# Carry by groups, C as weights, q ahead of gates 2 and 3 in a mixer-and-experts block

**Trace summary.** How to read it: one execution, slowest core, us unless ns; L and a number is a source line. 1 busy time by engine, 2 the same in 40 slices (tenths; PEclk the granted TensorE clock), 3 DMA queues, 4 the chain that set the end, 5 groups by cost and what they waited for, 6 DMA issues and landing times.

```text
span 665.1 us, 6438 instructions; the slowest of 8 cores (659.2 to 665.1 us)
## 1 busy us (share of the span) xinstructions
PE 524.4 (79%) x2016; PEld 268.9 (40%) x2016; DVE 458.9 (69%) x1173; ACT 164.0 (25%) x372; POOL 194.6 (29%) x186
## 2 busy tenths in 40 slices
PE   3999998999989998895967757648758648758764
PEld 1474675554545458842423323213323213223221
DVE  3979989779799866379385386385395395395344
ACT  3975732001132012132021021021021021021112
POOL 0136100001591004142732433433433323424300
PEclk9999999999987999896977787897788897788899
DMA  8997493559975686999999999999999999999994
GB/s 229 323 310 235 137 266 129 143 151 274 323 231 171 207 299 205 310 342 339 339 341 334 341 334 341 331 346 341 338 338 337 339 345 335 339 339 338 331 346 148
DMA packets 34738, 191.90 MB, mean 289 GB/s; under 512 B 3984, under 2 KB 4240, under 8 KB 17424
## 3 DMA queue, kind: packets, MB, share of 16 engines
q0 software_dynamic: 18432, 134.23, 59.3%
q1 hardware_dynamic: 15696, 56.52, 27.6%
q10 hardware_dynamic: 576, 0.74, 0.5%
HBM read 190.95 MB, written 0.52 MB: 288 GB/s over the span
## 4 chain that ended last, share of the span: by engine, by line
PE 36%; DMA 25%; DVE 22%; issue 11%; ACT 3%; POOL 1%; SPq 1%; POOLq 0%; DVEq 0%; ACTq 0%
DMA rows<-in_experts,idx 21%; PE main L953 10%; PE main L911 6%; PE main L913 6%; PE main L912 6%; PE main L1140 5%; DVE junk L1591 3%; DMA stage<-in_weights 2%; DMA x_rows<-in_x_rows 1%; DVE match L1577 1%; DVE wf L1233 1%; DVE match L1578 1%; DVE chosen L1579 1%; PE misc L1148 1%; DVE apart L1233 1%
## 5 line engine op out<-in xcount | busy, mean ns | idle before, releaser
L953 PE MATMUL main<-rows,diag 128*128 128x512 f32 x508 | 261.9, 677 | 110.4 <-ACT diag L724 110.3
L1591 DVE CUSTOM_DVE_ANT_0 junk<-rows,x_expert 128x1024 f32<-128x1024 f32 x128 | 154.1, 1225 | 122.7 <-DMA rows<-in_experts,idx 122.3
L953 PEld LDWEIGHTS main<-rows,diag 128*128 128x128 f32 x508 | 108.3, 218 | 263.9 <-ACT diag L724 132.5
L697 POOL DMA_INDIRECT rows<-in_experts,idx x128 | 141.2, 1103 | 245.4 <-PE main L953 186.6
L911 PE MATMUL main<-w,x_turned 128*128 128x512 bf16 (+1 forms) x192 | 67.5, 351 | 13.6 <-DVE w L1229 10.9
L885 ACT ACTIVATE gel<-hid 128x4 f32<-128x4 f32 (+2 forms) x37 | 7.7, 207 | 245.3 <-DVE hid L1591 245.3
L913 PE MATMUL main<-w,x_turned 128*128 128x512 bf16 (+1 forms) x192 | 67.3, 351 | 0.0
L912 PE MATMUL main<-w,x_turned 128*128 128x512 bf16 (+1 forms) x192 | 67.3, 351 | 0.0
L1233 DVE TENSOR_TENSOR wf<-wf 128x1024 bf16<-128x1024 f32 x44 | 56.3, 1352 | 0.4
L724 ACT ACTIVATE diag<-con,fac 128x128 f32<-128x128 f32 x127 | 41.2, 392 | 8.3 <-DVE fac L1192 8.3
L636 POOL TENSOR_SCALAR stat<-stat 128x1 f32<-128x1 f32 (+2 forms) x11 | 9.6, 869 | 93.0 <-ACT x_rows L743 46.9
(11 more groups left out here) (338 smaller groups left out, 627.6 us busy)
## 6 DMA issues: line engine op xcount, KB each, us to landing
wf<-in_weights SPq DMA_DIRECT2D x44, 512.0 KB, 8.6
wf<-in_weights SPq DMA_DIRECT2D x4, 2048.0 KB, 10.2
stage<-in_weights SPq DMA_DIRECT2D x20, 256.0 KB, 10.7
x_turned<-in_x_turned SPq DMA_DIRECT2D x8, 512.0 KB, 9.1
x_rows<-in_x_rows SPq DMA_DIRECT2D x8, 512.0 KB, 9.8
more_stage<-in_weights SPq DMA_DIRECT2D x12, 256.0 KB, 11.2
apart<-in_weights SPq DMA_DIRECT2D x4, 512.0 KB, 8.6
rows<-in_experts,idx POOLq DMA_INDIRECT x128, 21.9
```

The costliest lines, as they stand in the source:

```text
L697: pool.indirect_dma_start(buf[n % NBUF][:, :], None, ins["experts"], bass.IndirectOffsetOnAxis(idx[:, n:n + 1], 0)).then_inc(got[n % NBUF] ...
L953: mm = pe.matmul(sum_ps[j][:, :], diag[:, n % 8, :], buf[n % NBUF][:, D + j * HALF:D + (j + 1) * HALF], start=False, stop=n == LAST - 1)
L1591: dve.tensor_tensor_reduce(junk[:, n % 2, :], buf[n % NBUF][:, 0:D], xe[:, :], 1.0, 0.0, ALU.mult, ALU.add, hid[:, n:n + 1]).then_inc(dott ...
```

**Timings so far.**

| what | value |
|---|---|
| median of 3 runs | 666.81 us (665.88 to 667.62) |
| the profiled execution, its own time | 666.85 us |
| its span on the slowest core | 665.1 us |
| PE busy | 524.4 us, 79% |
| DVE busy | 458.9 us, 69% |
| ACT busy | 164.0 us, 25% |
| POOL busy | 194.6 us, 29% |
| DMA, 320 to 665 us | 0.96 busy, 330 GB/s |

**Reference program.**

```python
n = rms_norm(h, norm_mix)
q_r, k_r, v_r, g_r, u_s5, q_m, gates = split(n @ w_in)     # 512, 512, 512, 512, 256, 256, 3 * 1024
q_r, k_r = rope(q_r, positions), rope(k_r, positions) * 128 ** -0.5
ret = retention(q_r, k_r, v_r)                 # 4 heads, state per head 128 x 128, decay per head
ret = ret * rsqrt(mean(ret * ret) + eps) * silu(g_r)       # mean per head
# S5: 16 groups of 16 channels, 64 complex states per group
x[t] = lam * x[t - 1] + Bbar u[t]
y = Re(C x) + d * u_s5 ; y = gelu(y) ; lin, gate = split(y @ w_glu) ; ssm = lin * sigmoid(gate)
mattn = softmax(q_m k_m^T * 64 ** -0.5) v_m    # 4 heads of 64, 256 memory tokens
merged = sum over the three branches of sigmoid(gate_b) * (branch_b @ w_branch_b)
h = h + merged @ w_out
# experts: 8 heads, product keys 128 x 128, the best 16 of each head
h = h + sum over 8 * 16 of gelu(xn . u_exp[i]) * softmax_weight[i] * v_exp[i]
out = rms_norm(h, norm_final)
```

**Patch.** The `gm` products are made for each of two 64-state groups with its own 16 channels, instead of both groups against all 32, so that the table (`mtab`) and VectorE's sums over it are half as wide; a packed copy of B (`near`) is loaded and scaled for it. The product with C takes C as the weights and the states as the moving operand; its result stands with channels on partitions, and the step `yturn` (two transposes and a copy) and GpSimd's `skip` fall away, the latter replaced by two small multiplications on VectorE. The second half of the unturning moves from GpSimd to VectorE, right ahead of the attention scores. The sums of squares of the retention output move from VectorE to ScalarE, and factors are folded into neighbours. The core's own v is projected right behind its own k; q comes ahead of gates 2 and 3, and gate 3 behind the retention scores. The units of weights get other slots, and the first gathers other buffers.

```diff
--- before
+++ after
-SLOT = [0, 1, 2, 3, 6, 3, 5, 4, 2, 0, 3, 5, 4, 2, 1, 0, 3, 5, 4, 2]
+SLOT = [0, 1, 2, 3, 6, 3, 5, 4, 2, 0, 1, 3, 5, 2, 4, 0, 1, 3, 5, 2]
...
-    ("v", 5), ("v", 6), ("u", 5), ("u", 6), ("lturn", 2), ("lturn", 3), ("k", 5), ("k", 6), ("u", 7), ("gm", 0), ("gm", 1), ("uturn",),
-    ("gate", 0), ("gm", 2), ("gm", 3), ("gm", 4), ("k", 7), ("gm", 5), ("gate", 1), ("gm", 6), ("gm", 7), ("bu", 0), ("gate", 2), ("gate", 3),
-    ("q", 7), ("bu", 1), ("state", 5), ("state", 6), ("qkturn", 1), ("v", 7), ("qkturn", 0), ("ascore", 0), ("ascore", 1), ("score",),
-    ("g", 7), ("aturn", 0), ("aturn", 1), ("mix",), ("amix",), ("gate", 4), ("rturn",), ("y",), ("gate", 5), ("yturn",),
-    ("br", 0, 2), ("glu",), ("br", 0, 1), ("br", 1, 2), ("br", 1, 1), ("br", 0, 0), ("br", 1, 0), ("gturn", 0), ("gturn", 1), ("out_half", 0),
-    ("out_half", 1), ("out", 0), ("out", 1), ("hturn", 0), ("hturn", 1), ("wq", 0), ("score2", 0), ("wq", 1), ("score2", 1), ("wq", 2),
+    ("lturn", 2), ("lturn", 3), ("v", 5), ("u", 5), ("v", 6), ("u", 6), ("k", 5), ("u", 7), ("k", 6), ("state", 5), ("gm", 0), ("gm", 1),
+    ("uturn",), ("state", 6), ("gate", 0), ("gm", 2), ("gm", 3), ("gm", 4), ("k", 7), ("v", 7), ("gm", 5), ("gate", 1), ("gm", 6), ("gm", 7),
+    ("bu", 0), ("q", 7), ("bu", 1), ("gate", 2), ("qkturn", 1), ("qkturn", 0), ("ascore", 0), ("ascore", 1), ("score",), ("gate", 3), ("g", 7),
+    ("aturn", 0), ("aturn", 1), ("mix",), ("amix",), ("gate", 4), ("rturn",), ("y",), ("gate", 5), ("br", 0, 2), ("glu",), ("br", 0, 1),
+    ("br", 0, 0), ("br", 1, 2), ("br", 1, 1), ("gturn", 0), ("br", 1, 0), ("out_half", 0), ("gturn", 1), ("out_half", 1), ("out", 0), ("out", 1), ("hturn", 0), ("hturn", 1), ("wq", 0), ("score2", 0), ("wq", 1), ("score2", 1), ("wq", 2),
...
-    ("x", 5), ("own_low",), ("s5", 4), ("k", 4), ("mk",), *low(("gate", 0), 0, 4), ("mtab", 0), ("x", 6), ("mtab", 1), ("mtab", 2),
-    *low(("gate", 1), 0, 4), ("cs", 7), *low(("gate", 2), 0, 2), ("x", 7), ("k", 5), ("k", 6), *low(("gate", 2), 2, 4),
-    *low(("gate", 3), 0, 1), ("uturn",), ("gm", 0), ("gm", 1), ("gm", 2), ("gm", 3), *low(("gate", 3), 1, 3), ("k", 7),
-    *low(("gate", 3), 3, 4), *low("q", 0, 1), ("gm", 4), ("gm", 5), ("gm", 6), ("gm", 7), ("carry",), *low("q", 1, 3), ("scan", 0),
-    *low("q", 3, 4), *low("g", 0, 1), ("q", 7), ("scan", 1), ("ascore", 0), ("ascore", 1), ("score",), ("anorm",), *low("g", 1, 4),
-    *low(("gate", 4), 0, 4), ("g", 7), ("mix",), ("amix",), ("retained",), *low(("gate", 5), 0, 3), ("rturn",),
-    *low(("gate", 5), 3, 4), ("y",), *low(("br", 0), 0, 4), *low(("br", 1), 0, 4), ("glu",), ("br", 0, 2), ("br", 0, 1),
-    ("br", 1, 2), *low(("out", 0), 0, 1), ("br", 1, 1), ("br", 0, 0), ("br", 1, 0), ("gturn", 0), *low(("out", 0), 1, 2), *low(("out", 1), 0, 1),
-    ("gturn", 1), *low(("out", 1), 1, 2), *low(("out", 0), 2, 4), *low(("out", 1), 2, 4), ("out", 0), ("out", 1), ("hturn", 0),
+    ("x", 5), ("own_low",), ("s5", 4), ("k", 4), ("mk",), *low(("gate", 0), 0, 4), ("mtab", 0), ("mtab", 1), ("x", 6), ("mtab", 2),
+    *low(("gate", 1), 0, 4), ("x", 7), ("cs", 7), *low(("gate", 2), 0, 4), ("k", 5), *low(("gate", 3), 0, 4), ("k", 6), ("uturn",),
+    ("gm", 0), ("gm", 1), *low("q", 0, 4), ("gm", 2), ("gm", 3), ("gm", 4), ("k", 7), ("gm", 5), *low("g", 0, 3), ("gm", 6), ("gm", 7),
+    ("carry",), *low("g", 3, 4), ("scan", 0), ("q", 7), ("scan", 1), ("unturn", 1), ("ascore", 0), ("ascore", 1), ("score",), *low(("gate", 4), 0, 1),
+    ("anorm",), *low(("gate", 4), 1, 4), ("g", 7), *low(("gate", 5), 0, 1), ("mix",), ("amix",), ("retained",), *low(("gate", 5), 1, 4),
...
-    ("unturn", 0, 1), ("unturn", 1, 0), ("unturn", 1, 1), ("mix",), ("skip",), ("hnorm",), ("sel", 0),
+    ("unturn", 0, 1), ("mix",), ("hnorm",), ("sel", 0),
...
-BUF_SLOT = (1, 0, 3, 5, 4, 2)
+BUF_SLOT = (4, 0, 1, 3, 5, 2)
...
-    mtab = at("m", 0, "mtab", [P, 2, ST, HB, GW])
+    mtab = at("m", 0, "mtab", [P, 2, ST, HB, GN])
+    near = at("m", 12288, "near", [P, 2, ST, GN])
+    b_near = at("m", 13312, "b_near", [P, 2 * ST * GN])
...
+            elif k == "mix":
+                by_pe(act, s)
+                for hd in range(RH):
+                    cols = slice(RD * hd, RD * hd + RD)
+                    i = act.activation(s_t[:, cols], bank(s)[:, cols], ACT.Square, scale=col("qfac", hd), accum_out=ret_ss[:, hd:hd + 1])
+                i.then_inc(ret_sq, 1)
...
-                act.activation(gy[:, :], gy[:, :], ACT.Gelu_apprx_tanh).then_inc(gelu_done, 1)
-            elif k == "yturn":
-                by_pe(act, s)
-                act.activation(gy_t[:, :, :].rearrange("p a b -> p (a b)"), bank(s)[:, 0:SW], ACT.Copy).then_inc(misc_out["act"], 1)
+                act.activation(gy_t[:, :, :], gy[:, :, :], ACT.Gelu_apprx_tanh).then_inc(gelu_done, 1)
...
-                    mm = pe.matmul(ps[:, 224 * c:224 * (c + 1)].rearrange("p (b n) -> p b n", b=HB), tile(lam[:, c, :], st),
-                                   u_all[:, :, GW * st:GW * (st + 1)], start=True, stop=True)
+                    for g in range(2):
+                        rows = slice(P // 2 * g, P // 2 * (g + 1))
+                        mm = pe.matmul(ps[rows, CARRIED * c:CARRIED * (c + 1)].rearrange("p (b n) -> p b n", b=HB), tile(lam[:, c, :], st)[:, rows],
+                                       u_all[:, :, GW * st + GN * g:GW * st + GN * (g + 1)], start=True, stop=True)
...
-                for st in range(ST):
+                for ct in range(2):
                     for c in range(2):
-                        a, _ = CONST["c"]
-                        cst = con[:, a + GW * (ST * c + st):a + GW * (ST * c + st + 1)]
-                        mm = pe.matmul(ps[:, GW * st:GW * (st + 1)], tile(ws[:, st // 4, c, :], st % 4), cst, start=c == 0, stop=c == 1)
+                        for i in range(4):
+                            a = CONST["c"][0] + GW * (ST * c + 4 * ct + i)
+                            mm = pe.matmul(ps[GW * i:GW * (i + 1), P * ct:P * (ct + 1)], con[:, a:a + GW], tile(ws[:, ct, c, :], i),
+                                           start=c == 0, stop=c == 1, skip_group_check=True)
                 mm.then_inc(misc_full, 1)
-            elif k == "yturn":
-                pe.wait_ge(gelu_done, 1)
-                turn(s, [tile(gy, i) for i in range(2)])
             elif k == "glu":
                 ps = free(s)
...
-                wide = [P, ST, HB, GW]
+                wide = [P, ST, HB, GN]
                 lp = [lpow[:, c, :, :].unsqueeze(3).to_broadcast(wide) for c in range(2)]
-                bb = [bbar[:, c, :, :].unsqueeze(2).to_broadcast(wide) for c in range(2)]
...
+                    ts(skip[:, ct, :], bank(s)[:, ct * P:(ct + 1) * P], col("d", ct), None, ALU.mult)
...
+            elif k == "unturn":
+
+                ct = s[1]
+                c, sn = (etab[:, i, 4 * ct:4 * ct + 4, :].rearrange("p a b -> p (a b)") for i in range(2))
+                wr, wi = ws[:, ct, 0, :], ws[:, ct, 1, :]
+                t0, t1, t2 = (t[:, :] for t in prod[0:3])
+                tt(t0, wr, c, ALU.mult)
+                tt(t1, wi, sn, ALU.mult)
+                link(tt(t2, wr, sn, ALU.mult))
+                tt(wr, t0, t1, ALU.subtract)
+                link(tt(wi, wi, c, ALU.mult))
+                tt(wi, wi, t2, ALU.add).then_inc(x_ready, 1)
...
-                heads = lambda a: a.rearrange("p (h d) -> p h d", h=RH)
-                wide = [P, RH, RD]
-                out_done(s, tt(heads(ret[:, :]), heads(bank(s)), col("qfac").unsqueeze(2).to_broadcast(wide), ALU.mult))
+                dve.wait_ge(ret_sq, 1)
+                out_done(s, tt(ret[:, :], bank(s), gg[:, :], ALU.mult))
                 read_out(dve, s)
-                link(tt(s_t[:, :], ret[:, :], ret[:, :], ALU.mult))
-                dve.tensor_reduce(ret_ss, heads(s_t[:, :]), AX.X, ALU.add).then_inc(ret_sq, 1)
...
-                link(dve.tensor_reduce(mx[:, part], bank(s).rearrange("p (h m) -> p h m", h=2), AX.X, ALU.max))
-                ts(nb[:, part], mx[:, part], -MD ** -0.5, None, ALU.mult).then_inc(max_ready, 1)
+                dve.tensor_reduce(nb[:, part], bank(s).rearrange("p (h m) -> p h m", h=2), AX.X, ALU.max, negate=True).then_inc(max_ready, 1)
...
-                dve.wait_ge(yd_ready, 1)
-                out_done(s, tt(gy[:, :], gy[:, :], bank(s)[:, 0:SW], ALU.add))
+                out_done(s, tt(gy[:, :, :], skip[:, :, :], bank(s)[:, 0:SW].rearrange("p (a t) -> p a t", a=2), ALU.add))
```

More of the change, by code:

```diff
@@ L41 @@
 GW = 32
+GN = GW // 2
+CARRIED = 7 * GN
 SW = 256
@@ L76 @@
 CON_COLS = constant_columns()
+CON_KEPT = CONST["b_near"][0]
 CON_FIRST = CONST["ident"][0]
@@ new lines @@
+    ("gm", 0), ("gm", 1), *low("q", 0, 4), ("gm", 2), ("gm", 3), ("gm", 4), ("k", 7), ("gm", 5), *low("g", 0, 3), ("gm", 6), ("gm", 7),
+    ("carry",), *low("g", 3, 4), ("scan", 0), ("q", 7), ("scan", 1), ("unturn", 1), ("ascore", 0), ("ascore", 1), ("score",), *low(("gate", 4), 0, 1),
```

(74 more changed lines are left out.)

24 lines of the change are left out of this document (8 added, 16 removed).

**After the run.** Run time went down by 1.2%.

The changed kernel takes 658.15 us (median of 4 runs) against 667.21 us before: the ratio is 0.9883, 95% interval 0.9853 to 0.9914, so it is faster, by 9.06 us between the medians and by 5.7 to 9.8 us by the interval. Three of the four runs lie between 657.75 and 658.53 us, the fourth took 662.40 us. The profiled execution took 658.53 us, with a span of 656.5 us on its slowest core.

The account below looks back on a forecast made before the run. The prediction took TensorE to bound the stretch from about 130 to 245 us, VectorE close behind. Its terms, 4.0 + 1.3 + 0.5 + 1.0 = 6.8 us off the path, gave 660.0 us, range 655.0 to 666.0 us.

Parts of the forecast that it names:

- That TensorE sets the pace: From about 130 to 245 us TensorE, its list nearly always full, sets the pace, with VectorE running close behind.
- The 4.0 us for the gap near 186 us and the low clock behind it: At 180 to 190 us, TensorE's 2.9 us wait for a low half and 1.1 us of low clock mostly go.
- gates 2 and 3 as filling: TensorE gets gates 2 and 3 as work for the stretch of its 2.9 us gap, so the gap should mostly go.
- 1.3 us for the product with C: The product with C on TensorE takes 3 us or less instead of 4.3 us, with half as much weight to load.
- 0.5 us for the transposes: The transposes of yturn, about 0.5 us, go.
- 1.0 us for the clock: Behind the product with C, perhaps half of the low-clock time goes too, 1 us.
- That VectorE's relief would only make room: VectorE's savings and its added unturning fall in the stretch TensorE now bridges; none is counted in the 6.8 us.
- 5 us off the carry sums: VectorE is relieved of about 5 us in the carry sums, half of 10.6 us.
- 2 us off the norm: VectorE is relieved of some 2 us in the retention norm.
- 4.1 us of unturning: VectorE is given 4.1 us of unturning, six times 688 ns.
- The hand-on to the end: Gathers behind the late part move data at a nearly constant rate, so its gain reaches the end almost whole.
- The way to the other side: Unturning ahead of the scores makes VectorE the bound; TensorE waits 4 to 5 us: 671 us, 9% chance of slower.

**Why the size was right and most of the reasons were not.**

**The main cause.** VectorE's queue between the retention scores and the output product sets the time of the late part, and the change took work out of it. Making three quarters of the low halves of g's weights ahead of the scores, in time that VectorE spent waiting for q's projection (3.8 us before), was worth 4.7 us with the old order of TensorE, on top of the new product with C and the narrower carry (666.07 to 661.39 us). Put back behind the scores in the changed kernel, they cost 3.4 us (658.15 to 661.55 us). The sums of squares on ScalarE in place of three VectorE operations of 0.69 us are worth 2.25 us between the medians (660.40 to 658.15 us). These two are the larger part of the 9 us. The new product with C, worth nothing alone, adds up to 3.6 us once they are in (661.78 us with the old one put back).

**That TensorE sets the pace** was the step that failed. TensorE looked full at 5.00 of 5 us in most windows, and a busy TensorE was read as a bounding one; VectorE's 4.65 and 4.75 of 5 us was read as running close behind. Cutting TensorE's work by about 3 us at the product with C left the time at 667.64 us, and cutting the carry as well gave 666.07 us, against 666.97 us before in the same session: TensorE's saving turned into a wait for VectorE, on the slowest core 3.6 us for the merged branches where it had been 1.3 us. The Trainium skill, in Trainium Kernel Development and Optimization under Best Practices, warns that matmul busy time is a bad measure of how close a kernel is to its limit; the traces agree: from 190 to 225 us before the change TensorE was at 5.00 of 5 us with its weight loads busy for only 20.1 of the 35 us, and about 3 us of its work could go there without a gain.

**The 4.0 us for the gap near 186 us and the low clock behind it.** The gap did go, on all cores, and the term's size was near the 3.4 to 4.7 us measured for what removed it. But the reason given, gates 2 and 3 as filling, was wrong in the main. With the old TensorE order and only the three low halves moved, the waits for low halves fell from 3.7 to 1.1 us; with the new order and the three moved back, they were 4.6 us. What TensorE waited for was g's low halves, and filling ahead of g doesn't bring them sooner. What the low clock itself cost stays open: before the change each of the eight cores fell below 1.00 somewhere between 180 and 240 us, after it none did, and the kernel with the new order and the three low halves moved back shows one low stretch at 180 to 192 us on every core.

**The 1.3 us for the product with C, 0.5 us for the transposes and 1.0 us for the clock.** The product itself was mis-sized: its 32 passes start within 0.8 us in place of 3.9 us, 3 us less and not 1.3; each load of its weights fell from 192 to 110 ns. Whether the saving lies on the path depends on VectorE. In the old order it was worth 0 us; in the new one, putting the old form back costs 3.6 us, part of which is a wait of VectorE for the skip term (4.8 us on the slowest core, of which the late load of d accounts for about 3.5 and the longer product for about 1.3). The low clock behind the product isn't the product's alone: with the old order and the new product it came back behind the next wait, at 0.58 from 224 to 232 us, and with the new order and the old product it stayed at 1.00 on five of eight cores.

**That VectorE's relief would only make room.** The forecast set the 5 us off the carry sums and the 2 us off the norm against 4.1 us of unturning and gave the balance no value. The carry sums were mis-sized (10.6 to 6.8 us, 3.8 us less and not 5). Where the work stands decides. The carry sums lie ahead of the scores, where VectorE waits for TensorE anyway (on the slowest core 3.8 us for q's projection before, 5.1 us for the carry products in the changed kernel), and with the narrower carry alone the kernel took 664.88 us, an interval of 0.993 to 1.004 that leaves open whether it helps. The narrower carry also takes work from TensorE, which the forecast's sum left out: 24 of its passes took 1.30 us where 12 of the old ones took 2.27 us. The norm lies behind the scores and counts in full. The unturning on VectorE made no difference to the time: with it on GpSimd the kernel took 658.50 us, the scores 4.5 us earlier and the stretch behind them 4.2 us longer.

**The hand-on to the end.** This held. The query products begin 7.5 us earlier in the median of the cores, the last gather is issued 8.65 us earlier, and the kernel is 9.06 us shorter.

**The way to the other side**, VectorE as the bound by the unturning ahead of the scores, named the right engine, but the delay had a counterweight: the unturning does hold the scores back by 4.5 us (179.55 us with it on GpSimd), yet they come at 184.05 us against 183.5 us before, and behind them VectorE's queue got shorter.

The terms added to 6.8 us of the 9.06 measured. That the sum came near is partly luck: a term for TensorE's filling stood where one for VectorE's order belongs, and the norm's 2.25 us was left out. From the kernel with the new product, the narrower carry and g's low halves moved ahead (661.39 us) to the changed one (658.15 us) 3.2 us remain. If the norm's 2.25 us hold there too, about 1 us is left for q ahead of the gates, the slots, the buffers and the unturning together. These weren't tried one by one, and the parts don't simply add up: the product with C was worth nothing in the old order and up to 3.6 us in the new one.

**What to carry to other kernels.**

Before pricing a cut on a busy engine, look at what the other engine of the pair waits for in the same stretch: here VectorE had only short waits behind the scores (1.7 us at most on the slowest core before the change) and a single one of 3.8 us ahead of them, and work moved across that point was worth about its length: three operations of 1.35 us gave 3.4 to 4.7 us. When an engine's in-order list holds steps that feed a later product, ask which of them could already run while it idles; moving three operations gave 4.7 us, on top of two cuts that had given 0.9 us, where the whole change gave 9. And a part tested alone can be worth nothing before another part is in, so the parts are best tested in both directions, added to the old kernel and taken out of the new one.

**What the runs showed of the hardware.**

Matmuls whose outputs lie in different groups of 32 output partitions run beside each other: the 32 float32 passes of the product with C last 273 ns each and start within 0.8 us; before the change they lasted 276 ns and started within 3.9 us, each on all 128 output partitions. With two groups of 64 output partitions, 24 passes of the carry stood on the chain of waits with 1.30 us, where 12 passes on all 128 output partitions, with twice the columns, had 2.27 us. The Trainium skill, in TensorEngine Tiling (Array Packing) under Key Properties, says that different tiles can load weights and multiply in parallel; both rows agree.

GpSimd and VectorE can hold each other up in float32 tensor operations. The same GpSimd subtraction of 128x512 took 1.27 us in the first half of the unturning before the change and 9.77 us in the second, where it began 0.1 us behind a row of seven low halves on VectorE and ended 1.1 us behind them:

```profile
185.44 9.77 POOL L673 TENSOR_TENSOR ws<-scan_tmp,scan_tmp 128x512 f32<-128x512 f32 x1
```

```profile
185.34 8.77 DVE L1233 TENSOR_TENSOR wf<-wf 128x1024 bf16<-128x1024 f32 x7
```

VectorE lost nothing there (8.77 us for seven, and 8.85 us for seven in the changed kernel with GpSimd idle). In the run with only the unturning put back the subtraction took 4.76 us, and one of VectorE's low halves 2.00 us in place of about 1.36. The Trainium skill, in SBUF — State Buffer under SBUF: two separate sides, describes a port pair that whichever of the two engines starts first holds for a whole instruction while the other is blocked. The long waits fit that; GpSimd got no turn between the seven VectorE instructions.

The low clock isn't tied to a step. Before the change four of the eight cores fell below 1.00 between 186 and 192 us and four did not, with the same program, and in the profiled execution afterwards it fell there on none, nor anywhere from 180 to 240 us. On the slowest core before, it showed behind TensorE's wait of 2.9 us (0.78) and behind the product with C in its old form (0.50); in the kernel with only the new product, behind a wait of 3.4 us (0.58).
